# Four stages of a two-layer hybrid trunk: from a loop of barriered blocks to one block without barriers, and the last norm by token halves

## The diff under test

The stages become objects that only keep a program for each engine, and one block runs for every engine mixer 0, dense, mixer 1, MoE in turn. Mixer and feed-forward stages get semaphore sets of their own; SyncE clears one set while the other is in use, after every engine has counted that it left. Loads of the next stage go out once the buffers they overwrite have been read, and first weight units are split ahead of the norm's end. x and the constants come in parts, each awaited where it is used. The dense stage's last product and its adds to h go by token halves; so do the last scatter, norm and store, which move into the MoE stage. The loop of further passes stands behind one test of the pass count.

```diff
+        def mixer_block(layer):
+            block = Stage()
+            def pair_of(u):
+                return (u + layer) % 2
             def _(sp):
+                def load_unit(u):
+                    for f in range(2):
+                        if u >= MIX_SLOTS:
+                            sp.wait_ge(S["unit_lo"], 2 * (u - MIX_SLOTS) + f + 1)
+                        elif layer:
+                            sp.wait_ge(S_FFN["unit_lo"], 2 * (3 * DENSE_CHUNKS - 3 + u) + 2)
...
+                if layer:
+                    sp.wait_ge(S_FFN["xraw_ready"], 4)
+                    sp.dma_start(par[:, :], params[layer, :, :]).then_inc(S["small_loaded"], 16)
+                    load_cdg()
...
+                for u in range(0 if layer else 2, MIX_UNITS):
+                    if layer and u == 8:
+                        sp.wait_ge(G["dense_left"], 4)
+                        sp.sem_clear(range(ffn_sems[0], ffn_sems[-1] + 1))
+                        sp.sem_inc(G["dense_cleared"], 1)
+                    load_unit(u)
...
             def prepare(_):
+                if layer:
+                    act.wait_ge(G["mixer_cleared"], 1)
+                    act.sem_inc(G["begun_again"], 1)
+                    split_hi(0)
+                    norm_act(act, o, S, squares, lambda t: act.wait_ge(S_FFN["h_ready"], 2 * t + 2))
+                else:
+                    norm_act(act, o, S, squares, lambda t: act.wait_ge(G[f"h_loaded{t}"], 16))
...
         def dense_block():
+            def down_last(c_par, c, k, pair):
...
+                for t in range(TT):
+                    for i, (a, b) in enumerate(((0, 0), (0, 1), (1, 0))):
+                        for f in range(2):
+                            for m in range(2):
+                                last = pe.matmul(psum[4 + 2 * t + m][:, :], x[b][:, f, t * P:(t + 1) * P],
+                                                 w[a][:, f, m * 512:(m + 1) * 512], start=False,
+                                                 stop=i == 2 and f == 1)
+                    last.then_inc(S["unit_done" if t else "down_t0"], 1)
...
         def moe_block():
+                with eng.If(total > EXPERTS):
                     with eng.Fori(EXPERTS, PASSES) as r:
                         with eng.If(r < total):
                             body(r)
                         with eng.Else():
                             eng.nop()
+                with eng.Else():
+                    eng.nop()
...
+                sp.wait_ge(M["acc_lo_ready"], 4)
...
-                    for t in range(TT):
-                        scatter_add(t, total)
+                dve.wait_ge(S["unit_done"], total * n)
+                dve.tensor_copy(yexp[:, 512:DM], psum[5][:, :]).then_inc(S["y_ready"], 1)
+                for m in range(2):
+                    for t in range(TT):
+                        dve.wait_ge(S["scat_psum"], total * 2 + (m * TT + t))
+                        v = h[:, t, m * 512:(m + 1) * 512]
+                        dve.scalar_tensor_tensor(v, last_bank(t, m), 0.5, v, ALU.mult,
+                                                 ALU.add).then_inc(S["scat_taken"], 1)
...
-        with nc.Fori(0, LAYERS) as layer:
-            mixer_block(layer)
-            clear_semaphores()
-            with nc.If(layer < 1):
-                dense_block()
...
-            with nc.Else():
-                moe_block()
-            clear_semaphores()
+        with nc.Block() as block:
+            @block.tensor
+            def _(pe):
+                mixers[0].on_pe(pe)
+                dense.on_pe(pe)
+                mixers[1].on_pe(pe)
+                moe.on_pe(pe)
...
```

More of the change, by code:

```diff
@@ L161, in mixer_schedule, with product3 @@
     return out
[L164 to L179, removed]
+def product3(pe, out, operands, n, hi_ready=None, lo_ready=None, count=None):
     for i, (a, b) in enumerate(((0, 0), (0, 1), (1, 0))):
@@ L352, in hybrid_trunk, with sems @@
[L352 to L357, removed]
-        clear_semaphores()
-        def norm_act(act, o):
+            sel_ready selg_ready gather_psum selT_psum selT_ready y_ready scat_psum scat_taken"""
+        def sems(stage, names):
+            return {name: sem(f"{stage}_{name}") for name in names.split()}
@@ new lines, in _, with norm, inv_p, d_tok @@
+            @block.gpsimd
+            def _(pool):
+                o = Order(pool, S["pool_own"])
+                def norm(_):
+                    if layer:
+                        pool.wait_ge(G["mixer_cleared"], 1)
+                        pool.sem_inc(G["begun_again"], 1)
+                    else:
+                        pool.wait_ge(G["ident_loaded"], 32)
+                    norm_pool(pool, o, S)
+                    if layer:
+                        pool.sem_inc(G["dense_left"], 1)
+                def inv_p(s):
+                    if s >= 2:
+                        pool.wait_ge(S["inv_p_psum"], 2 * s)
+                        o.run(select_level(pool, s), S["dusel_ready"])
+                def d_tok(part):
+                    if part == 1:
+                        pool.wait_ge(S["d_ss_ready"], 1)
+                        pool.wait_ge(G["con_loaded"], 16)
+                        pool_rsqrt(pool, o, 16, 0.25, 1e-6, S["d_rs_ready"])
+                def d_o(_):
+                    pool.wait_ge(S["o_ss_ready"], 1)
+                    pool_rsqrt(pool, o, 8, 1.0 / P, 1e-6, S["o_rs_ready"])
+                def a_sq(_):
+                    pool.wait_ge(S["a_ss_ready"], 1)
+                    pool_rsqrt(pool, o, 8, 1.0 / P, 1e-5, S["a_rs_ready"])
+                steps = {"norm": norm, "d_tok": d_tok, "inv_p": inv_p,
+                         "d_o": d_o, "a_sq": a_sq}
+                for what, i in SCHED:
+                    if what in steps:
+                        steps[what](i)
@@ new lines, in _, with split_lo, prepare, meanwhile @@
+            @block.vector
+            def _(dve):
+                o = Order(dve, S["dve_own"])
+                TMPD = dtmp
+                def split_lo(half):
+                    u, f = divmod(half, 2)
+                    if u < MIX_UNITS:
+                        dve.wait_ge(S["unit_hi"], half + 1)
+                        cut = (slice(None), slice(f * UNIT // 2, (f + 1) * UNIT // 2))
+                        o.run(dve.tensor_tensor(w_lo[pair_of(u)][cut], raw[u % MIX_SLOTS][cut],
+                                                w_hi[pair_of(u)][cut].bitcast(F32),
+                                                ALU.subtract), S["unit_lo"])
+                def prepare(_):
+                    if layer:
+                        dve.wait_ge(G["mixer_cleared"], 1)
+                        dve.sem_inc(G["begun_again"], 1)
+                    o.run(dve.memset(dpad[:, :, 0:3], 0.0))
+                    o.run(dve.memset(cpad[:, :, 0:3], 0.0))
+                    if layer:
+                        split_lo(0)
+                    def meanwhile():
+                        dve.wait_ge(S["small_loaded"], 16)
@@ new lines, in conv @@
+                def conv(dst, src, w, n0, n1, bias, tap, ready):
+                    o.settle()
+                    for b in range(n0, n1):
+                        col = w[:, b * TAPS + tap:b * TAPS + tap + 1]
+                        if tap == 0 and bias is None:
+                            ins = dve.tensor_scalar(dst[:, b, :], src[:, b, 0:SEQ], col, None, ALU.mult)
+                        elif tap == 0:
+                            ins = dve.tensor_scalar(dst[:, b, :], src[:, b, 0:SEQ], col, bias[:, b:b + 1],
+                                                    ALU.mult, ALU.add)
+                        else:
+                            ins = dve.scalar_tensor_tensor(dst[:, b, :], src[:, b, tap:tap + SEQ], col,
+                                                           dst[:, b, :], ALU.mult, ALU.add)
+                        o.run(ins, ready if tap == TAPS - 1 and b == n1 - 1 else None)
@@ new lines, in project_out @@
+                def project_out(j):
+                    split_lo(2 * (U_OUT + j) + 3)
+                    split_lo(2 * (U_OUT + j) + 4)
+                    dve.wait_ge(S["unit_done"], U_OUT + j + 1)
+                    v = h[:, :, j * UC:(j + 1) * UC]
+                    o.run(dve.scalar_tensor_tensor(v, psum[j % 2][:, :].rearrange("p (t c) -> p t c", t=TT), 0.5,
+                                                   v, ALU.mult, ALU.add), S["f_out_taken"])
+                steps = {"stage": stage, "lambdas": lambdas, "c_coef": c_coef, "c_scan": c_scan, "c_conv": c_conv,
+                         "d_conv": d_conv, "c_gelu_arg": c_gelu_arg, "c_gelu": c_gelu, "d_silu": silu,
+                         "proj": lambda j: split_lo(j + 3),
+                         "norm": prepare, "c_gates": c_gates, "ba": ba_dve, "d_tok": d_tok,
+                         "d_cum": d_cum, "d_kk": d_kk, "inv_x": inv_x, "d_ks": d_ks, "d_o": d_o, "attn": attn,
```

(200 more changed lines are left out.)

2740 lines of the change are left out of this document (1317 added, 1423 removed).

## What the kernel has to compute

```python
for l in range(2):
    xn = rmsnorm(h, norm_mix[l])
    (aq, ak, av, bq, bk, bv, cx, cg, dq, dk, dv, dz, dbeta, da) = split_in_proj(xn @ w_in[l])
    o_a, o_b, o_c, o_d = diff_attention(...), moba_attention(...), rglru_mixer(...), gated_deltanet_mixer(...)
    branches = jnp.stack([o_a, o_b, o_c, o_d], axis=2)
    y_br = jnp.einsum('bsnw,nwd->bsnd', branches, w_branch[l])
    gates = jax.nn.sigmoid(jnp.einsum('bsd,dne->bsne', xn, w_gate[l]) + b_gate[l])
    h = h + jnp.sum(gates * y_br, axis=2) @ w_out[l]
    xn = rmsnorm(h, norm_ffn[l])
    h = h + (swiglu(xn, ...) if l == 0 else moe_swiglu(xn, ...))   # 1024x2816; 8 experts of 1024x3584
return rmsnorm(h, norm_final)
```

## Baseline

| what | value |
|---|---|
| median of 3 runs | 2073.23 us (2070.51 to 2073.6) |
| profiled execution | 2074.27 us, its span 2072.4 us |
| TensorE matmul / weight load busy | 1880.8 us (91%) / 1745.4 us (84%) |
| VectorE, ScalarE, GpSimd busy | 1562.6, 1166.7, 52.8 us |
| moved from HBM | 500.40 MB, 242 GB/s over the span |
| window 1600 to 1700 us (MoE) | TensorE busy 96.56 us, VectorE 96.00 us, DMA share 1.00, 415 GB/s, granted clock 1.00 |
| window 100 to 400 us (mixer) | TensorE busy 277.44 us, VectorE 193.39 us, DMA share 0.38, granted clock 0.97 |
| first square of the norm | starts at 10.66 us |

### Its profile

The page is one execution under the profiler, slowest core; times in us unless marked ns, Lnnn a source line. Parts: engine busy times, 40 slices in busy tenths (PEclk is TensorE's granted clock), DMA queues, the critical chain, the costliest instruction groups (busy, mean ns, idle before and its releaser), DMA issues. The chain is left out here.

```text
span 2072.4 us, 35630 instructions
## 1 busy us (share of the span) xinstructions
PE 1880.8 (91%) x13630; PEld 1745.4 (84%) x13630; DVE 1562.6 (75%) x1914; ACT 1166.7 (56%) x1374; POOL 52.8 (3%) x36
## 2 busy tenths in 40 slices
PE   6899989979996989998987898999999999999995
PEld 6889978979995988987987878998888888888884
DVE  5875565756553797557574898989999999999995
ACT  3543344424443543334533676668878888787873
POOL 0002100000000001200000000000000000000000
PEclk9999999999998999999997899999999999999998
DMA  5433233536551533233444798989999999999993
GB/s 193 137 115 102 93 122 125 170 119 248 182 182 33 172 125 120 93 112 102 151 155 186 281 368 357 353 338 379 412 412 400 420 400 421 386 421 395 412 396 125
DMA packets 84656, 503.39 MB, mean 243 GB/s; under 512 B 9376, under 2 KB 9376, under 8 KB 37280
## 3 DMA queue, kind: packets, MB, share of 16 engines
q1 hardware_dynamic: 84512, 501.49, 63.5%
HBM read 500.40 MB, written 1.05 MB: 242 GB/s over the span
## 5 line engine op out<-in xcount | busy, mean ns | idle before, releaser
L2113 DVE TENSOR_TENSOR wm_lo<-ring,wm_hi 128x2048 fp32r<-128x2048 f32 x322 | 729.6, 2285 | 3.7 <-ACT wm_hi L1961 3.2
L1961 ACT ACTIVATE wm_hi<-ring 128x2048 fp32r<-128x2048 f32 x322 | 604.7, 1910 | 14.6 <-DMA ring<-moe_units 14.5
L1048 DVE TENSOR_TENSOR w_lo<-raw,w_hi 128x1024 fp32r<-128x1024 f32 x208 | 262.3, 1267 | 180.0 <-ACT w_hi L779 178.8
L779 ACT ACTIVATE w_hi<-raw 128x1024 fp32r<-128x1024 f32 x208 | 217.0, 1054 | 288.5 <-PE banks_all L186 260.2
L1865 PE MATMUL banks_all<-wm_hi,xm 128*128 128x256 f32 x2016 | 291.7, 291 | 22.5 <-DVE xm L2097 22.5
L1865 PEld LDWEIGHTS banks_all<-wm_hi,xm 128*128 128x128 f32 x2016 | 267.9, 195 | 43.7 <-ACT wm_hi L1961 16.4
L1865 PE MATMUL banks_all<-wm_lo,xm 128*128 128x256 f32 x1792 | 258.3, 288 | 11.1 <-DVE wm_lo L2113 10.8
L186 PE MATMUL banks_all<-x_hi,w_hi 128*128 128x256 f32 x1568 | 237.1, 292 | 22.2 <-ACT w_hi L779 11.9
L1865 PEld LDWEIGHTS banks_all<-wm_lo,xm 128*128 128x128 f32 x1792 | 234.7, 195 | 16.3 <-DVE wm_lo L2113 15.5
L186 PE MATMUL banks_all<-x_hi,w_lo 128*128 128x256 f32 x1568 | 229.6, 287 | 18.1 <-DVE w_lo L1048 18.0
L186 PEld LDWEIGHTS banks_all<-x_hi,w_hi 128*128 128x128 f32 x1568 | 208.0, 195 | 31.1 <-ACT w_hi L779 12.7
(11 more groups left out here) (339 smaller groups left out, 2167.3 us busy)
## 6 DMA issues: line engine op xcount, KB each, us to landing
ring<-moe_units SPq DMA_DIRECT2D x336, 1024.0 KB, 7.7
raw<-mix_units SPq DMA_DIRECT2D x208, 512.0 KB, 3.7
work_c<-dense_units SPq DMA_DIRECT2D x16, 1024.0 KB, 4.8
raw<-dense_units SPq DMA_DIRECT2D x12, 1024.0 KB, 4.8
dcv<-dense_units SPq DMA_DIRECT2D x5, 1024.0 KB, 4.8
h<-x SPq DMA_DIRECT2D x1, 1024.0 KB, 7.2
gates<-cdiag SPq DMA_DIRECT2D x2, 512.0 KB, 4.7
out<-xs SPq DMA_DIRECT2D x2, 512.0 KB, 2.7
```

The source lines that it names most:

```text
L779: o.run(act.activation(dst, src, ACT.Copy, scale=scale), ready)
L1048: o.run(dve.tensor_tensor(w_lo[u % 2][cut], raw[u % MIX_SLOTS][cut], w_hi[u % 2][cut].bitcast(F32), ALU.subtract), S["unit_lo"])
L1961: act.activation(pair_at(p, place)[0], slot_at(place), ACT.Copy).then_inc(S["u_hi"], 1)
L2113: dve.tensor_tensor(b, slot_at(place), a.bitcast(F32), ALU.subtract).then_inc(S["u_lo"], 1)
```

## Forecast, written ahead of the run

Mixers bound by TensorE, MoE jointly by TensorE and expert-weight transfers; only dead stretches between stages go. 4 + 3.3 + 12.5 + 5 + 6 = 31, plus perhaps 2 for the clock: 33, so 2040 us, 8 in 10 between 2033 and 2048.

## Measured

Run time went down by 1.7%.

The changed kernel takes 2037.09 us (median of 4 runs, 2035.96 to 2037.65) against 2072.78 us for the kernel before on the same chip: a ratio of 0.9827, with a 95% interval of 0.9813 to 0.9841, 35.7 us less by the medians.

A forecast was written before the change was run, and what follows sets the result against it.

The forecast's parts named there:

- The second mixer: Dense stage to second mixer: without the loop's turn, parameter load and barrier 4.9 us remain; with split adds, 12.5 us gained.
- The start: Kernel start: x in halves and the table loaded meanwhile put the first square near 6 us instead of 10.66; gain 4.
- Two barriers of 1.65 us, 3.3 together: Mixer to dense stage and mixer to MoE stage: removing the barrier gains 1.65 us at each.
- Early expert loads buy nothing: MoE stage: the expert ring is full long before the first expert product, as routing comes first; no further gain.
- The passes that do not run: Loop of extra passes near the end: TensorE idles 6.36 us; one test over all leaves about 1.5, gaining 5.
- The end: Final norm behind serial copies, scatters, adds and a barrier: overlapping by halves takes an estimated 6 us less.
- Shorter phases at the low clock: After gaps: perhaps 2 us gained from shorter phases at the low clock.
- the MoE barrier: Mixer to MoE stage: one of the two barriers, removing it was to gain 1.65 us.
- The way to the other side: Second mixer's code fetches stall TensorE, or early expert loads slow last mixer units, by 35 us in all: 2076 us.

## Looking back

### Why the prediction held in its total, and which steps missed

**Main cause.** The time fell because idle stretches at the ends of the stages and of the kernel went, while the work in the stages stayed: the dense stage took 191.1 us before and after. The largest is the one between the dense stage and the second mixer, 21.4 us from the last add to the first product before and 7.5 after, 13.9 of 38.5 us of span. In it the turn of the hardware loop, the jump back to its start for the second layer, is the main part: with only the loop and its branch written out in the kernel before, barriers kept, last add to transposes fell from 16.3 to 7.7 us and the kernel from 2070.57 to 2062.71 us. Parts put back or taken out singly account for 22.6 to 23.7 of the 35.7 us: the loop 7.9, barriers with late loads 6.5, the start 4.6, the test over the passes 3.6 to 4.7. The end of the kernel (5.1 us in the traces), the adds by halves and the clock were not varied alone.

**The second mixer, predicted 12.5 us.** It was priced as the stretch at the MoE stage less its barrier. It measured 12.3 to the transposes, and another 1.6 to the first product, since the weights were ready. The size was right; the prediction named the loop's turn, the parameter load and the barrier together, and did not say that the turn is most of it (8.6 us). The other 3.7 us to the transposes are the difference between the kernel with only the loop written out and the changed one. By their timelines, 1.0 of it is the wait from the last add to the first instruction (1.1 us against 0.1). Another 1.2 is the square of the first token half, which the adds by halves hide; the prediction had 1. And 1.7 lie between GpSimd's root and the transposes, most of it the wait for parameters. GpSimd's own part grew by 0.2. Barriers at all three stage ends with the loads held back behind them cost 6.5 us (2045.78 against 2039.28 us), 4.3 of it at the second mixer.

**The start, predicted 4 us: too small.** The first product came 7.4 us earlier, and the first square at 4.99 us, not near 6. Putting back the whole loads and their barrier alone cost 4.6 us (2042.79 against 2038.2 us), about what the prediction had counted. It left out the step from transposes to product: with the weights loaded ahead of the gate matrices that went from 5.9 us to 3.9 and, with the whole loads and their barrier put back, to 3.5.

**Two barriers of 1.65 us, 3.3 together: missed at one of them.** Ahead of the dense stage last add to transposes fell by 1.5 us, as predicted. Ahead of the MoE stage it rose, from 6.5 to 7.0: VectorE splits two expert weights early, and meanwhile GpSimd's power instruction on 128x2 elements takes 2.62 us instead of 0.70. With the splits put back behind the norm it is 0.70 again and the stretch 4.9 us, so a barrier's 1.65 us can be had there too. The prediction did not count what the early splits cost.

**Early expert loads buy nothing: held.** With the splits behind the norm, transposes to first expert product took 27.15 us with the loads held behind a barrier and 27.16 us without.

**The passes that do not run, predicted 5 us.** Before against after the traces give 3.2 us, and 0.5 in the chunk behind. Taking the test away from the changed kernel cost 4.0 us of idle time and 0.5 us behind it. The 1.5 us that the prediction left for the test were too few: TensorE still idled 3.18 us.

**The end, predicted 6 us.** Last product to end fell from 19.4 to 14.3 us, so 5.1. The two token halves overlap less than they could: GpSimd's first instruction for the second half took 1.09 us instead of 0.19 and ended 0.05 us after VectorE's scaling of the first half. No run changed this part alone.

**Shorter phases at the low clock, predicted 2 us.** Here the traces give more. The router's matmuls took 4.47 us instead of 7.00, as the granted clock was at 2.4 GHz for 2.8 us of them, and mixer 0 took 1.7 us less, mixer 1 1.0 and the inner MoE stage 1.3. None of this was foreseen with its size, and the first two do not follow from shorter gaps: the router's matmuls ran at the low clock behind idle stretches of 5.7 to 7.3 us and partly at the high one behind 7.7. Mixer 0 took 432.8 us in both profiles of the change, but 435.1 us in the run that moved splits in the later stages only and left the start and mixer 0 as they are, and 434.6 us with the start put back. The granted clock dips in other places there: from 414 to 439 us it is 0.93 in both profiles of the change and 0.86 with the splits moved. That this makes the difference is not shown. So this gain is not one that the change can be relied on to bring.

The total came out 2.9 us below the predicted 2040, with terms too small (start, clock) and terms too large (the MoE barrier, the passes, the end) partly cancelling. That it came so close is in part luck. Against the traces, the prediction had too little for the start (by 3.4 us), the second mixer (1.4), the dense stage's end (0.7) and the clock with the inner stages (4.5), and too much for the MoE barrier (2.1), the passes (1.3) and the end (0.9). The way to the other side, 35 us of stalls of the written-out code or of the last mixer units (which on top of the forecast makes 2075 us, not 2076), is not seen: the second mixer took 434.2 us after and 435.1 before.

### What to carry to other kernels

Read the stage ends of a timeline as chains from the last result of one stage to the first product of the next, and price each by a like stretch that lacks the suspected cost; a hardware loop over large bodies can cost several times what a stage end with its barrier does (8.6 us for the turn against 1.65 here, of which about 0.5 was a branch and 0.6 to 0.7 a barrier alone). What is moved forward into a wait is free only for the engine that waits: a two-input VectorE instruction put there delayed a tiny GpSimd instruction on the chain by 1.9 us. Differences of a microsecond or two behind an idle stretch can be the clock's, so compare the granted clock there before a cause is named.

### What the runs showed of the hardware that was not expected

- A GpSimd instruction on 128x2 elements took 2.62 us in four profiles in which two VectorE splits of 128x2048 with both inputs in SBUF ran at its time, and 0.70 us in the four profiles without them. The last norm of the changed kernel shows the like with VectorE's scaling instruction, whose inputs are h and the gain row in SBUF (timeline):

```profile
2026.44 0.19 POOL L2179 TENSOR_SCALAR small<-small 128x1 f32<-128x1 f32 x1 [932.70 <-ACT xraw L2167]
...
2027.45 1.29 DVE L2456 SCALAR_TENSOR_TENSOR xs<-h,small,con 128x1024 f32<-128x1024 f32 x1 [1.42 <-POOL small L2180]
...
2027.70 1.09 POOL L2179 TENSOR_SCALAR small<-small 128x1 f32<-128x1 f32 x1 [0.37 <-ACT xraw L2167]
```

GpSimd's second TENSOR_SCALAR on 128x1 takes 1.09 us and ends at 2028.79, just behind VectorE at 2028.74.

- Stepping through a loop of six turns whose bodies are skipped went with 6.3 to 7.2 us of idle TensorE; one test over all of it still left 3.0 to 3.2 us.
- The router's 32 matmuls took 4.4 to 4.5 us in the four profiles with 7.7 us of idle TensorE before the transposes, and 7.00 us in the four with 5.7 to 7.3 us. In both groups the transposes themselves ran at 1.2 GHz. A longer gap thus went with the earlier return to 2.4 GHz here. But the first four are also the kernels whose first expert splits stand ahead of the norm, and no run varied the gap alone, so the cause stays open.
